# A weight load of the second expert waits for the first two experts' gathered rows

### Which function is being tuned?

```python
def grouped_moe(h, w_router, b_router, w_gate, w_up, w_down):
    t = h.reshape(B * L, D)
    aff = jax.nn.sigmoid((t @ w_router).astype(jnp.float32))
    sel = aff + b_router.astype(jnp.float32)
    gscore = lax.top_k(sel.reshape(-1, N_GROUPS, EXPERTS_PER_GROUP), 2)[0].sum(-1)
    gbest = jnp.argmax(gscore, axis=-1)
    ...
    _, idx = lax.top_k(jnp.where(in_group, sel, -jnp.inf), TOP_K)
    ...
    hid = jax.nn.silu(jnp.einsum('td,edf->tef', t, w_gate)) * jnp.einsum('td,edf->tef', t, w_up)
    y = jnp.einsum('tef,efd->td', hid * gate[:, :, None].astype(hid.dtype), w_down)
```

### What does the change do?

Before it issues the load of the second expert's down weights (r = 2), SyncE waits until the first gather of each of the two row buffers has landed (`xg_in[0]` and `xg_in[1]`). The load itself, its buffer and everything else stay as they were.

```diff
         for r in (1, 2):
             sp.wait_ge(S["psum_full"], NTH["ada", 9 + r] + 1)
+            if r == 2:
+                for b in range(2):
+                    sp.wait_ge(xg_in[b], 16)
             load(1, r, 1)
```

### What does the profiler show before the change?

One profiled execution on the slowest core, in us unless ns is written; L12 is line 12 of the kernel. 1 busy time (PEld: TensorE's weight loads), 2 busy tenths in 40 slices (PEclk: granted clock), 3 DMA queues, 4 the chain that ended last, 5 costly groups with the idle time before them and its releaser, 6 DMA issues.

```text
span 712.0 us, 11891 instructions
## 1 busy us (share of the span) xinstructions
PE 675.1 (95%) x4927; PEld 398.6 (56%) x4927; DVE 243.4 (34%) x524; ACT 149.8 (21%) x326; POOL 151.5 (21%) x183
## 2 busy tenths in 40 slices
PE   3899999999999999999879999999999999999985
PEld 3557546565447775544575546566546654665432
DVE  5310099900225873332475211110111011101196
ACT  6112100111156771121301111101101110111032
POOL 5127930900033631213010300000100010001500
PEclk9999999999999999999989999999999999999998
DMA  9994760608967003390693899979999999999713
GB/s 327 388 326 73 235 233 1 237 0 345 300 243 302 10 1 120 133 339 29 220 372 118 284 374 382 392 267 418 391 385 399 417 378 382 391 420 360 251 74 142
DMA packets 50855, 186.17 MB, mean 261 GB/s; under 512 B 7200, under 2 KB 9785, under 8 KB 46576
## 3 DMA queue, kind: packets, MB, share of 16 engines
q1 hardware_dynamic: 43568, 163.18, 61.1%
q0 software_dynamic: 7120, 22.17, 9.3%
q10 hardware_dynamic: 112, 0.04, 0.0%
HBM read 163.13 MB, written 22.31 MB: 260 GB/s over the span
## 4 chain that ended last, share of the span: by engine, by line
PE 88%; DMA 5%; DVE 3%; issue 1%; ACT 1%; SPq 0%; POOL 0%; DVEq 0%; ACTq 0%
PE bank L1871 12%; PE bank L1580 12%; PE bank L1878 10%; PE bank L1704 10%; PE bank L1903 5%; PE bank L1894 5%; PE bank L1643 5%; DMA slots<-in_w_ada 4%; PE bank L1585 4%; PE bank L1523 3%; PE bank L1886 3%; PE bank L1541 3%; PE bank L1738 2%; PE bank L1858 2%; PE bank L1911 2%; PE bank L2037 1%
## 5 line engine op out<-in xcount | busy, mean ns | idle before, releaser
L1580 PE MATMUL bank<-ra,slots 128*128 128x512 f32 x192 | 83.3, 594 | 0.4 <-DVE ra L918 0.4
L1871 PE MATMUL bank<-rb,rc 128*128 128x512 f32 x160 | 70.2, 595 | 0.0
L1704 PE MATMUL bank<-slots,rc 128*128 128x512 f32 x160 | 69.9, 593 | 0.0
L1254 DVE TENSOR_TENSOR rc<-re,bank 128x256 f32<-128x256 f32 (+1 forms) x32 | 10.2, 359 | 160.8 <-PE bank L1878 88.4
L1580 PEld LDWEIGHTS bank<-ra,slots 128*128 128x128 f32 x192 | 36.1, 190 | 45.6 <-issue 44.6
L1463 POOL COPY gi<-ridx 128x1 uint32<-128x1 uint32 x16 | 2.9, 184 | 248.7 <-PE bank L1858 223.3
L581 ACT ACTIVATE rb<-bank 128x512 f32<-128x512 f32 (+1 forms) x64 | 30.3, 524 | 109.5 <-PE bank L1580 49.7
L933 DVE SCALAR_TENSOR_TENSOR re<-re,cwT 128x670 f32<-128x670 f32 x60 | 52.3, 948 | 0.0
L1871 PEld LDWEIGHTS bank<-rb,rc 128*128 128x128 f32 x160 | 30.0, 190 | 37.3 <-issue 37.2
L1878 PE MATMUL bank<-slots,rc 128*64 128x256 f32 x448 | 50.6, 381 | 0.0
L1704 PEld LDWEIGHTS bank<-slots,rc 128*128 128x128 f32 x160 | 29.9, 190 | 34.9 <-issue 34.9
(11 more groups left out here) (322 smaller groups left out, 960.9 us busy)
## 6 DMA issues: line engine op xcount, KB each, us to landing
slots<-in_w_ada SPq DMA_DIRECT2D x10, 2048.0 KB, 12.6
slots<-in_moe_w_gate SPq DMA_DIRECT2D x8, 2048.0 KB, 12.5
rb<-in_moe_w_gate SPq DMA_DIRECT2D x8, 2048.0 KB, 11.8
slots<-in_moe_w_up SPq DMA_DIRECT2D x8, 2048.0 KB, 13.5
slots<-in_moe_w_down SPq DMA_DIRECT2D x8, 2048.0 KB, 13.8
rb<-in_moe_w_up SPq DMA_DIRECT2D x8, 2048.0 KB, 13.1
rb<-in_moe_w_down SPq DMA_DIRECT2D x8, 2048.0 KB, 11.3
scratch_yd<-rb SPq DMA_DIRECT2D x1, 7680.0 KB, 21.2
```

Of the source, the lines that this page charges most:

```text
L1580: ins = mm(b[:, :], w[:, k, m * P:(m + 1) * P], hT[:, k, 0:NLAT], start=k == 0, stop=k == KD - 1)
L1704: ins = mm(b[:, :], mT[:, k, i * P:(i + 1) * P], wo[k // 4][:, k % 4, 512 * hf:512 * hf + 512], start=k == 4, stop=k == 3)
L1871: ins = mm(bank[2 + q][:, :], rows[:, k, :], w[:, k, :], start=k == 0, stop=k == KD - 1)
```

### What were the times without the change?

| | |
|---|---|
| time, median of 3 runs | 714.11 us |
| span of the profiled execution | 712.0 us |
| TensorE busy (PE) | 675.1 us, 95% |
| VectorE busy (DVE) | 243.4 us, 34% |
| ScalarE busy (ACT) | 149.8 us, 21% |
| GpSimd busy (POOL) | 151.5 us, 21% |
| the chain that ended last | PE 88%, DMA 5%, DVE 3% |
| bytes moved by DMA | 186.17 MB, mean 261 GB/s |

### What was expected?

The prediction took the first gather, slowed by the down load beside it, to bound the kernel where the change acts. Transposes at 370.9 instead of 373.8 us give at most 2.9, expected 2.7 us: 714.11 - 2.7 = 711.4 us, range 710.6 to 713.2 us.

### What happened to the run time?

Run time went down by 0.78%.

The changed kernel took 709.07 us (709.01 to 709.39, 4 runs) against 714.25 us before (713.57 to 714.94, 4 runs): ratio 0.9922, interval 0.9908 to 0.9936. Measured again, with more executions, it took 709.36 us (708.88 to 711.25) against 713.82 us (711.63 to 716.04): ratio 0.9948, interval 0.9928 to 0.9969. The ratios are measured ones and not quotients of the two medians. So the gain is 4.5 to 5.2 us by the medians, 3.7 to 5.6 us by the ratios; 2.7 us were forecast.

What follows compares the result with a forecast made beforehand.

Steps and rivals of the forecast that it cites:

- a gather left alone: First gather without the down load beside it: lands in 4.6 us instead of 7.90 us, at 370.4 us.
- warming matmuls of 4.55 us: TensorE before the first expert's transposes: warming runs from 366.20 to 370.75 us, so transposes start near 370.9 us.
- 6.4 us of slack to VectorE: At the table matmuls (391.06 us): VectorE's product, which they need, ends 6.4 us ahead, at 384.65 us.
- the load to be in time: Second expert's down weights: issued near 372 us, landed by 385 us, first read by TensorE at 418.12 us.
- the gain would reach the end: From the second expert's down matmuls on: TensorE work is the chain and releases the loads, so 2.7 us reach the end.
- what follows can move up by as much: Work behind the first transposes, up to the table matmuls and beyond: can start earlier by the same expected 2.7 us.
- strongest way to a slower kernel: First expert's transposes and matmuls and later loads: held up by over 2.7 us, about 716 us; chance of slower 0.05.
- The likelier miss: First gather: its 7.90 us is mostly own latency and the up load's tail; 1 us back, about 713 us; no separate chance.

### Why was the prediction right in its mechanism and too small in its size?

**The cause.** The second expert's 2 MB of down weights were in flight beside the first gather and delayed its landing, which TensorE waits for. With the load issued behind the gathers these landed in 4.3 to 5.5 us over four traces (two of them with other warming calls), against 7.7 to 8.5 us over three traces of the kernel before. So the work behind the wait started 3.2 to 3.6 us earlier, counted from the gather's issue; the rest of the gain came with TensorE's clock (below). When the load was issued in its old place and once more in the new one, the gathers took 8.0 to 8.4 us and the kernel 714.05 us, 1.0005 of the kernel before (0.9994 to 1.0016): the whole gain was gone. In the kernel before, the DMA engines moved about 410 GB/s until about 372 us; both transfers had landed by 373.7 us. The Trainium skill, in DMA: Bandwidth & Descriptors, section Issuing engines are not separate DMA queues, says that transfers started by different engines run on the same 16 DMA engines and interleave; the trace agrees, with a gather issued by GpSimd that 2 MB issued by SyncE held back by about 3 us.

**What was right.** The prediction took 4.6 us for a gather left alone, from the quickest later gather; it measured 4.5 to 5.5 us in the changed kernel. It let the transposes start at 370.9 us, held by warming matmuls of 4.55 us; they started at 370.73 us. That this agrees so closely is partly luck: the warming matmuls took 4.35 us in this trace, but 2.92 us in the second one, where the gather's landing held the transposes until 370.45 us. It gave 6.4 us of slack to VectorE; the product ended at 384.80 us, still 1.6 us ahead of the table matmuls at 386.41 us. It held the load to be in time; it landed by 380.5 us for a use at 413.63 us. And it expected that the gain would reach the end; the 4.49 us at the table matmuls are still 4.4 us in the span.

**What failed.** The step "what follows can move up by as much" (by the 2.7 us of the earlier start) took the work behind the landing to be as long as before. It was shorter, since TensorE's clock was part of the price of this wait. Before, TensorE idled 3.06 us and then ran the transposes and the warming calls behind them at a granted clock of 0.50 to 0.53: 3.36 us to the first gate matmuls. After, it ran them at 1.00: 1.87 us. So the sum for the first trace of each kernel is 3.22 us for the earlier start, counted from the gather's issue, and 1.49 us for the clock, less 0.08 us in the gate matmuls and 0.14 us by which the gather was issued later: 4.49 us. The prediction had 2.7 us for the first term and nothing for the second. Over three traces of the kernel before and two of the kernel after the means are 3.55 us for the start (8.28 less 4.73), 1.40 us for the transposes and warming calls (3.31 less 1.91) and 0.36 us for the gate matmuls (14.17 less 13.81), 5.3 us in all, and the medians of the timed executions differ by 4.5 and 5.2 us.

**How far the clock's part is shown.** In every trace in which TensorE idled 2.90 us or more before the transposes (five) these took 1.94 or 1.95 us; in every one with 1.30 us or less (six) 1.04 to 1.13 us. In four of the five the clock stood at 1.00 when the idle time began and fell to 0.50 within it. In the fifth, of the changed kernel without the warming calls ahead of the transposes, it had fallen earlier, under the matmuls that make the row lists, and stayed at 0.50 through the idle time. In that kernel the start stayed as early (4.48 us after the issue), and it took 712.21 us, 0.9985 of the kernel before (0.9973 to 0.9996), where the changed kernel had 0.9948 (0.9928 to 0.9969): here the low clock costs time without a later start. Its trace shows 2.0 us of that between the gather's issue and the table matmuls. The opposite test did not show it: more warming calls in the kernel before gave full-clock transposes and a gate start 1.43 us earlier in the trace, but 1.0005 of the time (0.9990 to 1.0020). In that traced execution 1.69 us were lost in the last stage to another fall of the clock. With the last stage kept busy too, the kernel took 0.9995 of the time (0.9983 to 1.0008), and in its trace the warming calls themselves ran at the half clock and outlasted the landing. The changed kernel with more warming calls, which start the transposes later at a full clock, took 712.02 us. So the split of the gain in the timed medians between earlier start and clock is not settled; the traces put it near two thirds and one third.

The Trainium skill, in TensorE: Matmul & The Clock Gate, section HAM oscillation — how this bites in real kernels, describes the same pattern: a wait for a DMA between bursts of matmuls lets the clock fall, and the next burst starts cold. The traces here agree, with 1.00 before and 0.50 behind a wait of 3.06 us, and 1.00 behind one of 1.30 us.

**The feared rivals.** The prediction's strongest way to a slower kernel was that the moved load would slow the first expert's matmuls. It runs beside them now, from 372.83 to about 380.5 us, and the gate and up matmuls took 13.81 us against 13.73 us before: 0.08 us. From the table matmuls to the end of the span it took 321.2 us against 321.1 us, so the loads behind it cost nothing either, and 716 us was far off. The likelier miss, that the gather's time is mostly its own latency, fell with the landing in 4.5 us.

### What carries over to other kernels?

Look for a small transfer that the critical engine waits for and that shares the DMA engines with a large one that isn't needed for another 40 us; moving the large one behind it, into time in which the DMA engines stood idle, won 4.5 to 5.2 us here. When a wait of TensorE goes away, look at the granted clock of the work behind the wait as well: that work may get shorter too, and the gain is then more than the wait. Filling the wait with more warming matmuls gained nothing clear of noise here (1.0005 and 0.9995 of the time): their own duration followed the clock, and in one trace they outlasted the wait.

### What did the runs show of the hardware that was not expected?

The 24 warming matmuls of one and the same program took 2.92 us in one execution and 4.35 us in another (granted clock 1.00 and 0.64), and 44 of them, in three kernels with ten more calls, 6.79, 7.59 and 8.02 us. They were thought of as a fixed floor of 4.55 us. The reason is another fall of the clock, before the wait for the gather begins: in ten of the eleven traces it went to 0.50 for some microseconds while TensorE was working, as here in the kernel before, and in all but the one without warming calls it was back at 1.00 before the warming matmuls ended.

```profile
366.80:370.00 3.20, 3.20 (x17) 3.20 (x17) 2.75 (x14) 0.00 (x0) 0.96 (x2) 0.50 1.02 403
```

It came during or shortly behind 20 matmuls of two columns each, which follow a pause of about 0.46 us; but the eleventh trace, without the fall, has these too, so what brings it about stays open.

Half of the load, 1 MB issued 5.5 us ahead of the first gather, delayed the gathers by 0.3 us only, while 2 MB delayed them by about 3 us. The 1 MB was in flight beside the first gather for 3.3 us, until 369.1 us, so why it costs so much less than half of what 2 MB cost is not shown.
